# Early modulation chunks loaded into memory used later, and a first projection block that goes k-tile by k-tile

### What is the reference?

```python
mod = silu(c) @ ada_w + ada_b              # 1024 -> 6 * 1024, for latent and context
sh1, sc1, g1, sh2, sc2, g2 = split(mod)
h = rms_norm(x, norm_mix_pre) * (1.0 + sc1) + sh1
proj = h @ w_in                            # 1024 -> 3072
xl, yl, q, k, v, g = split(proj)
lru_out = (rglru(conv(xl), fwd) + rglru(conv(xl), bwd)) * gelu(yl)
ret_out = rms(retention(q, k, v, fwd) + retention(q, k, v, bwd)) * silu(g)
x = x + g1 * rms_norm(concat(lru_out, ret_out) @ w_out, norm_mix_post)
h = rms_norm(x, norm_ffn_pre) * (1.0 + sc2) + sh2
f = expert_choice_swiglu(h)                # 16 experts, 1024 -> 2048 -> 1024
x = x + g2 * rms_norm(f, norm_ffn_post)
```

### What does the change do?

Modulation chunks 0, 1, 2, 3 and 7 are loaded into slots of `late` (the memory of later w_hi, w_lo and act_lo parts), so that all eight chunks and projection chunk 0 are issued without a wait; ring order and semaphore counts follow. Block 2 is computed before the projection. The first projection block starts with the five high-by-high matmuls of k-tile 0, and its chunk 1 goes k-tile by k-tile, with chunk 1's low part made right after that of k-tile 4. ScalarE waits for all eight chunks ahead of chunk 1's high part, and its three small loads move behind chunk 2's. The core of the diff:

```diff
@@ -54,14 +54,18 @@
 N_ADA = 2 * len(ADA_BLOCKS)
 
 
-LANDING = ([("a", i) for i in range(4)] + [("w", 0)] + [("a", i) for i in range(4, 8)] + [("w", i) for i in range(1, 12)] + [("a", 8), ("a", 9), ("a", 10), ("a", 11), ("w", 12),
+FRONT = {0: 1, 1: 2, 2: 4, 3: 5, 7: 10}
+LANDING = ([("a", i) for i in range(4, 7)] + [("w", i) for i in range(12)] + [("a", 8), ("a", 9), ("a", 10), ("a", 11), ("w", 12),
            ("a", 12), ("a", 13), ("w", 13), ("a", 14), ("a", 15), ("w", 14)] + [("a", i) for i in range(16, 20)]
            + [("w", 15)] + [("a", i) for i in range(20, 24)])
 PLACE = {who: p for p, who in enumerate(LANDING)}
+RAW_NEXT = [(len(LANDING) + g) % RAW for g in range(RAW)]
+RAW_USES = [len(range(at, len(LANDING), RAW)) for at in RAW_NEXT]
 PER_E = 24
 N_BODY = N_EXP + 8
 FIRST_BANKS = (3, 6, 7)
 LATE_ORDER = (1, 4, 0, 2, 3, 5, 6, 7, 8, 9)
+USES = RAW_USES + [int(slot in FRONT.values()) for slot in LATE_ORDER] + [0] * (RING - RAW - LATE)
 DVE_COLS = 1536
 
 
@@ -378,8 +383,18 @@
     def _(sync):
         for t in range(TILES):
             sync.dma_start(x_in[:, t, :], x_lat[t * P:(t + 1) * P, :] if t < 4 else x_ctx).then_inc(x_ld[t], 16)
+        def front_load(i):
+            sync.dma_start(late[:, FRONT[i], :].rearrange("p (k n) -> p k n", n=512), prologue_source("a", i)).then_inc(front_in[i], 16)
+
+        for i in range(4):
+            front_load(i)
+        prologue_load(sync, PLACE["w", 0])
+        for i in range(4, 7):
+            prologue_load(sync, PLACE["a", i])
+        front_load(7)
         for p, who in enumerate(LANDING):
-            prologue_load(sync, p)
+            if p >= RAW:
+                prologue_load(sync, p)
             if who == ("w", 15):
                 sync.wait_ge(ada_row, 10)
                 sync.dma_start(mg1[2:3, :], ada_b[16:24, :].rearrange("(o a) b -> o (a b)", o=1)).then_inc(gbias1, 16)
@@ -485,10 +497,14 @@
             h_out(kt)
         act.wait_ge(lam_abs, 1)
         nc.scalar.activation(sm[:, S_EXP:S_EXP + 8], sm[:, S_ABS:S_ABS + 8], ACT.Exp, scale=-1.0).then_inc(lam_exp, 1)
+        act.wait_ge(ada_used, 8)
         split_hi(act, 1)
         for kt in range(4, KT):
             h_out(kt)
         split_hi(act, 2)
+        act.dma_start(rw[:, :, :], router_w.rearrange("(k p) n -> p k n", p=P)).then_inc(rw_in, 16)
+        act.dma_start(rope_c, rope[0]).then_inc(rope_in, 16)
+        act.dma_start(rope_s, rope[1]).then_inc(rope_in, 16)
 
         def yl_out(ct):
             win_ready(act, 0, ct)
@@ -777,9 +793,13 @@
         def ada_half(i, bank, half):
 
             a = 2 * i + half
-            p = PLACE["a", a]
-            pe.wait_ge(raw_in[p % RAW], 16 * (p // RAW + 1))
-            w = raw[:, p % RAW, :].rearrange("p (k n) -> p k n", n=512)
+            if a in FRONT:
+                pe.wait_ge(front_in[a], 16)
+                w = late[:, FRONT[a], :].rearrange("p (k n) -> p k n", n=512)
+            else:
+                p = PLACE["a", a]
+                pe.wait_ge(raw_in[p % RAW], 16 * (p // RAW + 1))
+                w = raw[:, p % RAW, :].rearrange("p (k n) -> p k n", n=512)
             for k in range(4):
                 last = mm(psum[bank][32 * k:32 * k + 32, :], cond[:, 4 * half + k, :], w[:, k, :], start=(half == 0), stop=(half == 1))
             last.then_inc(ada_used, 1)
@@ -789,11 +809,11 @@
             for half in range(2):
                 ada_half(i, bank, half)
 
-        def columns(i, bank, at):
+        def columns(i, bank, at, row0=0):
 
             pe.wait_ge(ada_row, i + 1)
             for q in range(4):
-                last = mm(psum[bank][:, at + 2 * q:at + 2 * q + 2], rows[:, q * P:(q + 1) * P], selc,
+                last = mm(psum[bank][:, at + 2 * q:at + 2 * q + 2], rows[:, row0 + q * P:row0 + (q + 1) * P], selc,
                           start=True, stop=True)
             last.then_inc(col_ps, 1)
 
@@ -820,7 +840,9 @@
         ada_half(1, 6, 1)
         turn_x(6)
         turn_x(7)
-        columns(1, 4, 128)
+        columns(1, 4, 128, 512)
+        pe.wait_ge(ada_row, 1)
+        ada_block(2, 5)
 
         def lru_gates(s):
 
@@ -864,34 +886,52 @@
 
         for n in range(N_WOUT):
             bi, half = n // 2, n % 2
-            chunk_ready(pe, n)
+            if n >= 2:
+                chunk_ready(pe, n)
             wh, wl = chunk_view(w_hi, n, 512), chunk_view(w_lo, n, 512)
             if n == 0:
-                for k in range(4):
-                    h_ready(pe, k)
+                pe.wait_ge(hi_done, 1)
+                pe.wait_ge(h_hi, 1)
+                bank_free(0, 0)
+                for u in range(TILES):
+                    if u < 4:
+                        mm(psum[u][:, :], wh[:, 0, u * P:(u + 1) * P], hT_hi[:, 0, 0:LAT], start=True, stop=False)
+                    else:
+                        mm(psum[4][:, :], hT_hi[:, 0, LAT:], wh[:, 0, :], start=True, stop=False)
+                chunk_ready(pe, 0)
+                h_ready(pe, 0)
+                for u in range(TILES):
+                    if u < 4:
+                        mm(psum[u][:, :], wh[:, 0, u * P:(u + 1) * P], hT_lo[:, 0, 0:LAT], start=False, stop=False)
+                        mm(psum[u][:, :], wl[:, 0, u * P:(u + 1) * P], hT_hi[:, 0, 0:LAT], start=False, stop=False)
+                    else:
+                        mm(psum[4][:, :], hT_hi[:, 0, LAT:], wl[:, 0, :], start=False, stop=False)
+                        mm(psum[4][:, :], hT_lo[:, 0, LAT:], wh[:, 0, :], start=False, stop=False)
+            if n < 2:
+                for k in range(1 - n, 4):
+                    kk = 4 * n + k
+                    if kk == 4:
+                        chunk_ready(pe, 1)
+                    h_ready(pe, kk)
                     for u in range(TILES):
-                        if k == 0:
-                            bank_free(0, u)
                         if u < 4:
                             last = three(psum[u][:, :], wh[:, k, u * P:(u + 1) * P], wl[:, k, u * P:(u + 1) * P],
-                                         hT_hi[:, k, 0:LAT], hT_lo[:, k, 0:LAT], k == 0, False)
+                                         hT_hi[:, kk, 0:LAT], hT_lo[:, kk, 0:LAT], False, kk == 7)
                         else:
-                            last = three(psum[4][:, :], hT_hi[:, k, LAT:], hT_lo[:, k, LAT:], wh[:, k, :], wl[:, k, :], k == 0, False)
-                    if k == 3:
+                            last = three(psum[4][:, :], hT_hi[:, kk, LAT:], hT_lo[:, kk, LAT:], wh[:, k, :], wl[:, k, :], False, kk == 7)
+                        if kk == 7 and u < 4:
+                            last.then_inc(win_ps, 1)
+                    if kk in (3, 7):
                         last.then_inc(w_used, 1)
-                    if k == 0:
-                        pe.wait_ge(ada_row, 1)
-                        ada_block(2, 5)
-                    if k == 1:
+                    if kk == 1:
                         pe.wait_ge(ada_row, 2)
-                        ada_block(3, 6)
+                        ada_half(3, 6, 0)
                         pe.wait_ge(col_rd, 1)
                         columns(2, 7, 128)
-                    if k == 2:
+                        ada_half(3, 6, 1)
+                    if kk == 2:
                         pe.wait_ge(col_rd, 3)
-                        columns(3, 7, 128)
-                for kt in range(4, KT):
-                    h_ready(pe, kt)
+                        columns(3, 7, 128, 512)
                 continue
             for u in range(TILES):
                 if half == 0:
@@ -1223,7 +1263,9 @@
             dve.wait_ge(ada_used, 2 * i + 2)
             if i == 7:
                 dve.wait_ge(out_lru, 16)
-            elif i:
+            elif i in (2, 3):
+                dve.wait_ge(col_ps, i - 1)
+            elif i > 3:
                 dve.wait_ge(col_ps, i if i < 8 else i - 1)
             cp(dst[:, :], psum[bank][:, :]).then_inc(ada_row, 1)
 
@@ -1267,7 +1309,7 @@
         for kt in range(6):
             xT_out(kt)
         col_out(0, 7, 128)
-        row_copy(1, 6, rows[:, 0:512])
+        row_copy(1, 6, rows[:, 512:1024])
         xT_out(6)
         xT_out(7)
         col_out(1, 4, 128)
@@ -1281,15 +1323,16 @@
         h_lo_out(2)
         row_copy(2, 5, rows[:, 0:512])
         col_out(2, 7, 128)
-        row_copy(3, 6, rows[:, 0:512])
+        row_copy(3, 6, rows[:, 512:1024])
         col_out(3, 7, 128)
         aff_half(1)
-        for kt in range(4, KT):
-            h_out(kt)
-            if kt >= 5:
-                if kt - 1 in (4, 6):
-                    h_lo_out(kt - 1)
+        h_out(4)
+        h_out(5)
+        h_lo_out(4)
         split_lo(dve, "dve", 1)
+        h_out(6)
+        h_out(7)
+        h_lo_out(6)
         h_lo_out(7)
         split_lo(dve, "dve", 2)
 
```

(12 more changed lines are left out.)

### Where does the old version spend its time?

The page is one execution under the profiler, slowest core; times in us unless marked ns, Lnnn a source line. Parts: engine busy times, 40 slices in busy tenths (PEclk is TensorE's granted clock), DMA queues, the critical chain, the costliest instruction groups (busy, mean ns, idle before and its releaser), DMA issues.

```text
span 1472.7 us, 25199 instructions
## 1 busy us (share of the span) xinstructions
PE 1365.7 (93%) x11028; PEld 591.2 (40%) x11028; DVE 670.5 (46%) x1235; ACT 278.1 (19%) x466; POOL 123.5 (8%) x76
## 2 busy tenths in 40 slices
PE   4899999979949999999999999999999999999992
PEld 3687776647823333333333333333333333333330
DVE  4546654442554353544535345353452534335344
ACT  5323454221510111011110101101010110101012
POOL 1222421211000000000000000000000000000000
PEclk9899999999959999999999999999999999999996
DMA  9521121676589999999999999999999999999984
GB/s 351 182 90 57 57 72 33 225 278 235 192 320 402 413 396 412 395 397 413 397 412 397 396 412 392 414 393 395 412 393 411 391 406 395 393 413 387 409 342 152
DMA packets 124275, 479.82 MB, mean 326 GB/s; under 512 B 11534, under 2 KB 13834, under 8 KB 107788
## 3 DMA queue, kind: packets, MB, share of 16 engines
q1 hardware_dynamic: 115234, 458.79, 79.3%
q0 software_dynamic: 3072, 10.49, 3.0%
q10 hardware_dynamic: 5866, 8.99, 2.0%
HBM read 464.59 MB, written 13.64 MB: 325 GB/s over the span
## 4 chain that ended last, share of the span: by engine, by line
PE 75%; DMA 10%; issue 6%; DVE 5%; ACT 2%; POOL 1%; SPq 0%; ACTq 0%; POOLq 0%; DVEq 0%
PE bank L1132 27%; PE bank L1137 14%; PE bank L1149 14%; PE bank L1154 7%; DMA late<-in_exp_up 3%; PE bank L369 3%; PE bank L371 3%; PE bank L370 3%; DMA raw<-in_w_out 2%; DMA arena<-in_exp_up 2%; DMA raw<-in_exp_up 2%; DMA raw<-in_ada_w 1%; PE bank L837 1%; PE bank L784 1%; PE bank L924 1%
## 5 line engine op out<-in xcount | busy, mean ns | idle before, releaser
L1132 PE MATMUL bank<-late,xs_t 128*32 128x512 f32 x1040 | 248.2, 594 | 7.2 <-DMA late<-in_exp_up 7.1
L1134 PE MATMUL bank<-late,xs_t 128*32 128x512 f32 x1040 | 246.0, 594 | 0.0
L1636 DVE SCALAR_TENSOR_TENSOR arena<-bank,gate,arena 64x512 f32<-64x512 f32 x64 | 73.3, 1145 | 288.0 <-ACT arena L726 286.0
L1588 DVE STREAM_TRANSPOSE arena<-arena 32x256 f32<-32x256 f32 x372 | 161.8, 435 | 71.9 <-PE bank L1154 66.1
L726 ACT ACTIVATE arena<-bank 64x512 f32<-64x512 f32 x64 | 37.7, 588 | 781.8 <-PE bank L1137 781.0
L1149 PE MATMUL bank<-late,arena 128*32 128x512 f32 x1280 | 153.0, 592 | 0.0
L1137 PE MATMUL bank<-late,xs_t 128*16 128x512 f32 x1040 | 137.8, 596 | 0.0
L1132 PEld LDWEIGHTS bank<-late,xs_t 128*32 128x32 f32 x1040 | 68.4, 110 | 161.3 <-issue 161.2
L1588 DVE STREAM_TRANSPOSE xs_t<-arena 32x256 f32<-32x256 f32 x192 | 83.5, 435 | 104.9 <-DMA arena<-xn_rows,slot_tok 102.1
L1132 PE MATMUL bank<-raw,xs_t 128*32 128x512 f32 x512 | 123.5, 599 | 3.1 <-DMA raw<-in_exp_up 2.2
L1134 PE MATMUL bank<-raw,xs_t 128*32 128x512 f32 x512 | 122.4, 600 | 0.0
(11 more groups left out here) (257 smaller groups left out, 1739.5 us busy)
## 6 DMA issues: line engine op xcount, KB each, us to landing
late<-in_exp_down SPq DMA_DIRECT2D x82, 1024.0 KB, 19.7
late<-in_exp_gate SPq DMA_DIRECT2D x65, 1024.0 KB, 21.2
late<-in_exp_up SPq DMA_DIRECT2D x65, 1024.0 KB, 21.2
raw<-in_exp_gate SPq DMA_DIRECT2D x32, 1024.0 KB, 20.1
raw<-in_exp_up SPq DMA_DIRECT2D x32, 1024.0 KB, 19.1
arena<-in_exp_gate SPq DMA_DIRECT2D x31, 1024.0 KB, 20.7
arena<-in_exp_up SPq DMA_DIRECT2D x31, 1024.0 KB, 20.7
raw<-in_ada_w SPq DMA_DIRECT2D x24, 1024.0 KB, 8.5
```

The costliest lines, as they stand in the source:

```text
L1132: mm(psum[banks[b]][32 * i:32 * i + 32, :], lat[i], g[:, j, c], start=first, stop=final)
L1134: mm(psum[banks[b]][64 + 32 * i:96 + 32 * i, :], lat[i], u[:, j, c], start=first, stop=final)
L1588: last = nc.vector.transpose(dst[:, :, 0:32], src[s0:s0 + 32, :].rearrange("p (k f) -> p k f", k=KT)[:, :, q:q + 32])
L1636: stt(hid_out(0, CAP_L, b), rows4(psum[banks[b]][64:128, :]), gate[64:128, p:p + 1], rows4(sgl[64:128, b, :]), ALU.mult, ALU.mult)
```

### What were the times without the change?

| | |
|---|---|
| median of three runs | 1478.9 us (1472.89 to 1480.43) |
| span of the profiled execution | 1472.7 us |
| TensorE (PE) busy | 1365.7 us, 93% |
| VectorE (DVE) busy | 670.5 us, 46% |
| ScalarE (ACT) busy | 278.1 us, 19% |
| PE busy / granted clock, 20 to 40 us | 15.25 of 20 us / 0.83 |
| PE busy / granted clock, 55 to 70 us | 9.06 of 15 us / 0.77 |
| PE busy / granted clock, 70 to 110 us | 40 of 40 us / 1.00 |

### What happened to the run time?

Faster: a run takes 1.1% less time than it did.

The changed kernel takes 1460.4 us (median of 4 runs, 1458.26 to 1462.08), the kernel before, run beside it, 1479.2 us (4 runs, 1472.89 to 1480.43). The ratio is 0.989 with a 95% interval of 0.9861 to 0.9919, that is 12 to 21 us less (16 us at 0.989; the medians stand 18.8 us apart). The two profiled executions differ by less than the medians: their spans are 1472.7 and 1459.5 us, 13.2 us apart.

What follows compares the result with a forecast made beforehand. The prediction took a TensorE and VectorE chain, not transfers, to bound the front. Gains of 5 + 4.5 + 1.5 = 11 us, less a little for reappearing waits, took 1478.9 us to 1468.5 us, range 1461 to 1477.

Steps and rivals of the forecast that it cites:

- What bounds the front: Where the change acts, one chain through TensorE and VectorE sets the time, not transfers; both TensorE waits end on VectorE subtractions.
- The first gap: 4.75 us idle before the first projection matmul; filling it pulls the first half-block forward by 1.9 + 1.2 + about 2 = 5 us.
- The second gap: 5.94 us idle before the second half-block; k-tile order removes about 4.5 us of wait, perhaps 1 to 2 us of slow matmuls.
- What happens behind the front: TensorE stays full from 70 to 110 us, experts begin earlier; a little is taken off for waits reappearing in recurrence and attention.
- The slower outcome: Unthrottled chunks and the ScalarE wait delay splits; some 100 matmuls at 0.43 us cost 20 against 11 us, giving 1488; slower 0.06.

### Why the direction was right and the size too small

**The main cause.** In the kernel before, TensorE stood idle for 4.75 us before the first projection matmul and for 5.94 us before the second half of the first projection block, both in the first 61 us, and each time was then granted half its clock, for 5.2 and 4.4 us. The new order of TensorE's and VectorE's work fills the first gap and removes most of the second. That is 12.5 us at the start of the second projection block (76.93 us before, 64.44 us after), and two undone parts show which piece brings what: with the second half-block put back to token tile by token tile the second block starts at 71.53 us and the kernel takes 1469.0 us; with modulation block 2 and the first high-part matmuls back behind the first gap it starts at 70.8 us and the kernel takes 1469.9 us; with both parts in place it takes 1460.4 us.

**What bounds the front: right.** The forecast was that TensorE and VectorE, not transfers, set the time there. With all eight chunks loaded through the four-slot ring again, and everything else as in the changed kernel, the time is 1461.6 us and chunk 1 starts at 51.16 us instead of 50.70 us. So the part of the change that gives it its name, loads without a wait, carried no share that can be measured. In the changed kernel TensorE does wait 0.85 us for a chunk of modulation block 2, which lands near 29.7 us (the forecast said 29), but it then waits another 0.42 us for VectorE's low part, so the transfer does not set the time.

**The first gap: right, sized a little low.** The forecast was 5 us: 1.9 for the modulation block, 1.2 for five matmuls, about 2 for the pace. The trace has 5.75 us at the fourth column transfer, the last one that the second half waits for (50.73 against 44.98). Ahead of k-tile 1 the terms are 1.85 us (the block, 38.96 to 40.81), five matmuls of 0.23 us, and 2.6 us of pace (k-tile 0 took 6.06 us before, 15 matmuls of 0.23 us are 3.4 us), so the pace was the term that was too small. With block 2 and the high parts put back behind a gap of 4.76 us, k-tile 0 was slow once more: 6.2 us from its first matmul to the block behind it.

**The second gap: right, sized a little low.** The forecast was 4.5 us of wait and 1 to 2 us of pace. The trace has 4.7 us (10.43 at the start of chunk 1 less 5.75) and 2.1 us (the half-block takes 13.7 us instead of 15.8). With matmuls put into this gap in the old kernel, the half-block behind it takes 13.7 us too, with the other engines at work as before: the pace is the clock's. The Trainium skill ("TensorE: Matmul & The Clock Gate", Part 1) names the two levels, 1.2 and 2.4 GHz, and says that the slow one is the default and that activity lifts it; the traces agree, with matmuls 0.43 us apart at a granted clock of 0.5 and 0.23 us apart at 1.0.

**What happens behind the front: wrong.** The forecast took a little off its 11 us, for waits that would reappear in the recurrence and attention stages, and came to 10.4 us. This is the step that failed. No such loss came: the traces are 12.5 us apart at the first gate matmul, 14.5 us at the first expert matmul and still 13.2 us at the end. What is gained there has another source, for which the forecast had no term. After idle stretches of 2.25 to 2.63 us among the gates the clock fell to half 12 times out of 18 in six traces, 3 of 3 in the one of before and 2 of 3 in the one of after. The one that kept its clock accounts for the 1.8 us by which the lead grows among the first eight gate steps. With these stretches filled by unused matmuls, the old kernel falls from 1478.3 to 1471.3 us, so they do cost time; the old and the new kernel, both filled, stand 14.4 us apart.

So of the 18.8 us between the medians (16 us by the ratio, 12 to 21 by its interval) 12.5 us are the front's, and the profiled executions show 1.8 us more from the gates. How the rest is made up is not shown. Four runs of a kernel whose runs differ by up to 12 us leave some us to luck, and idle stretches of the attention stage, which nothing filled, are likewise followed by half the clock in one place and by the full clock in another. That the median fell 0.6 us below the range and not just inside it is a matter of this size.

The scatter goes along with the clock. The old kernel ran from 1470 to 1482 us on the same inputs: the fastest of its first 15 comparison runs had a span of 1468.2 us at a mean granted clock of 0.968, the slowest 1478.9 us at 0.963. With the three stretches filled, its 12 runs spread over 7.7 us (1467.67 to 1475.32). The same page of the Trainium skill, in Part 1, says that the monitor behind the gate runs freely and does not start with the kernel, so that the number of slow matmuls differs between runs of one kernel. The traces fit that, as the same stretch is followed by half the clock in the trace of one kernel and by the full clock in that of another; no kernel was traced twice. Whether a shift of the front changes how often this happens behind it was not settled. The old kernel with only its second gap filled fell by 6 to 13 us, 1 us of it in the front of its trace, but each kernel left one trace, and a chance of six runs is not excluded.

**The slower outcome** that was named, 100 matmuls at the slow pace because of late splits, did not come: the split of chunk 1 began 9.4 us earlier (48.90 against 58.28), and the high part that it needs, delayed by the new ScalarE wait for the eighth chunk, was ready at 43.5 us.

### What carries over to other kernels?

Count an idle stretch of TensorE on the chain as the wait plus the slow matmuls behind it: here 4.75 and 5.94 us of waiting cost 2.6 and 2.1 us more. Work that is ready early (the high part of a split product, the next conditioning block) is best put into such a gap, and a reduction should go in the order in which its k-tiles arrive. Before a load is made to wait for nothing, look at which wait of TensorE ends last: here it was one for VectorE, the DMA engines were busy nearly all the time until 36 us, and taking the waits out of the load queue brought at most half a us.

### What was not expected of the hardware?

Idle stretches of TensorE as short as 2.25 us were followed by half the granted clock, in 12 of 18 cases of 2.25 to 2.63 us, while one of 3.67 us was not. 28 unused matmuls in three such stretches made a kernel of 1478 us faster by 3 to 8 us. In a kernel with several such stretches, medians of four runs are not good to a us: here 18.8 us between medians stood against 13.2 us between the profiled spans.
